# Expert numbers of each block of heads made and released in two halves of eight

**Profile.** The page is one execution under the profiler, slowest core; times in us unless marked ns, Lnnn a source line. Parts: engine busy times, 40 slices in busy tenths (PEclk is TensorE's granted clock), DMA queues, the critical chain, the costliest instruction groups (busy, mean ns, idle before and its releaser), DMA issues.

```text
span 820.1 us, 7020 instructions; the slowest of 8 cores (812.4 to 820.1 us)
## 1 busy us (share of the span) xinstructions
PE 622.6 (76%) x2808; PEld 336.8 (41%) x2808; DVE 338.3 (41%) x526; ACT 141.2 (17%) x200; POOL 205.7 (25%) x163
## 2 busy tenths in 40 slices
PE   8899999999999999999984045565555465466665
PEld 7688666687777767854531011111111111011111
DVE  3532745243212444145459996335334343333200
ACT  3484662322032212011211010000000000000100
POOL 0110011000000001001055748443544544544200
PEclk9899999999999999999997565556656655755799
DMA  8998743788646323999879999999999999999996
GB/s 184 341 318 293 246 165 154 276 296 278 246 157 235 147 103 150 320 342 346 328 244 337 346 343 336 329 343 342 344 318 345 344 342 330 339 342 345 337 334 239
DMA packets 33890, 235.94 MB, mean 288 GB/s; under 512 B 3809, under 2 KB 3937, under 8 KB 5697
## 3 DMA queue, kind: packets, MB, share of 16 engines
q0 software_dynamic: 19168, 137.27, 49.0%
q1 hardware_dynamic: 14546, 98.06, 34.2%
q10 hardware_dynamic: 144, 0.17, 0.1%
HBM read 234.96 MB, written 0.52 MB: 287 GB/s over the span
## 4 chain that ended last, share of the span: by engine, by line
PE 48%; DMA 39%; DVE 5%; issue 3%; POOL 2%; ACT 1%; SPq 1%; another core or an unknown queue 0%; DVEq 0%; POOLq 0%; ACTq 0%
DMA late<-peer_v,vbuf 32%; PE psum L734 6%; DMA ring_more<-peer_v,vbuf 6%; PE psum L672 4%; PE psum L674 3%; PE psum L673 3%; PE psum L706 3%; PE psum L756 3%; PE psum L707 3%; PE psum L708 3%; PE psum L1090 3%; PE psum L689 2%; PE psum L745 2%; PE psum L690 2%; PE psum L691 2%
## 5 line engine op out<-in xcount | busy, mean ns | idle before, releaser
L1090 PE MATMUL psum<-late 128*64 128x512 f32 x232 | 92.9, 946 | 62.7 <-DMA late<-peer_v,vbuf 62.6
L1484 DVE SCALAR_TENSOR_TENSOR ring<-ring,late 128x2048 f32<-128x2048 f32 x37 | 84.3, 2290 | 103.6 <-DMA ring<-peer_u,vbuf 103.6
L1090 PE MATMUL psum<-ring_more,late 128*64 128x512 f32 x128 | 50.4, 931 | 71.3 <-DVE late L1492 44.0
L1109 DVE TENSOR_TENSOR w_parts<-ring,w_parts 128x2048 fp32r<-128x2048 f32 x23 | 53.2, 2313 | 81.2 <-ACT w_parts L456 81.1
L1090 PE MATMUL psum<-ring,late 128*64 128x512 f32 x152 | 52.0, 820 | 40.2 <-DMA ring<-peer_v,vbuf 40.2
L1090 PEld LDWEIGHTS psum<-late 128*64 128x64 f32 x232 | 20.3, 195 | 136.7 <-DMA late<-peer_v,vbuf 104.6
L444 POOL DMA_INDIRECT late<-peer_v,vbuf x29 | 50.9, 1755 | 66.9 <-PE psum L1090 62.6
L706 PE MATMUL psum<-w_parts,act 128*128 128x512 f32 x128 | 52.7, 412 | 5.0 <-DVE act L1189 2.8
L1090 PEld LDWEIGHTS psum<-ring_more,late 128*64 128x64 f32 x128 | 11.0, 193 | 110.3 <-DVE late L1492 50.0
L456 ACT CAST w_parts<-ring 128x2048 fp32r<-128x2048 f32 x24 | 45.6, 1902 | 57.3 <-PE psum L708 19.9
L1484 DVE SCALAR_TENSOR_TENSOR ring_more<-ring_more,late 128x2048 f32<-128x2048 f32 x16 | 36.6, 2290 | 43.2 <-DMA ring_more<-peer_u,vbuf 43.2
(11 more groups left out here) (233 smaller groups left out, 938.5 us busy)
## 6 DMA issues: line engine op xcount, KB each, us to landing
ring<-weights SPq DMA_DIRECT2D x65, 1024.0 KB, 9.1
late<-weights SPq DMA_DIRECT2D x10, 1024.0 KB, 14.5
ring<-x_tok SPq DMA_DIRECT2D x8, 1024.0 KB, 15.9
ring_more<-weights SPq DMA_DIRECT2D x5, 1024.0 KB, 18.8
ring<-x_t SPq DMA_DIRECT2D x3, 1024.0 KB, 21.0
ring<-x_t SPq DMA_DIRECT2D x4, 256.0 KB, 9.3
ring<-weights SPq DMA_DIRECT2D x4, 256.0 KB, 9.3
late<-sub_keys POOLq DMA_DIRECT2D x1, 1024.0 KB, 12.1
```

The source lines that it names most:

```text
L1090: last = nc.tensor.matmul(psum[OWN * e:OWN * (e + 1), H_BANKS[i]], spread[:, b % 2, k], v_rows[:, BLOCK * c:BLOCK * (c + 1)], start=False, ...
L1109: nc.vector.tensor_tensor(w_lo[:, w % 2], buffer(turn_of(m)), w_hi[:, w % 2].bitcast(F32), ALU.subtract).then_inc(s_w_lo, 1)
L1484: nc.vector.scalar_tensor_tensor(out=row, in0=row, scalar=1.0, in1=n2, op0=ALU.mult, op1=ALU.mult, accum_out=dots[:, r:r + 1]).then_inc(s_ ...
```

**Old kernel.**

- three timed runs: 825.2, 825.84, 885.74 us; median 825.84 us
- the profiled execution: 821.81 us
- its span, first to last instruction, slowest core (core 1): 820.1 us
- spans of the eight cores: 812.4 to 820.1 us
- PE busy: 622.6 us (76%)
- DVE busy: 338.3 us (41%)
- POOL busy: 205.7 us (25%)
- ACT busy: 141.2 us (17%)
- moved by DMA: 235.94 MB, 288 GB/s over the span

**Computes.**

```python
q = einsum('td,de->te', x, w_q).reshape(T, 8, 2, 128)
s = einsum('thcd,hckd->thck', q, sub_keys)            # 128 keys for each of two halves
sc, si = top_k(s, 16)
cand = (sc[:, :, 0, :, None] + sc[:, :, 1, None, :]).reshape(T, 8, 256)
top_sc, top_ci = top_k(cand, 16)
i1 = take_along_axis(si[:, :, 0], top_ci // 16, -1)
i2 = take_along_axis(si[:, :, 1], top_ci % 16, -1)
experts = i1 * 128 + i2                               # 16 experts per head and token
gates = softmax(top_sc)
# per token, over 8 heads x 16 experts:
a = gelu(x . expert_u[experts]);  y = sum(gates * a * expert_v[experts])
```

**Modification.** The expert numbers of a block are made in two halves of eight and each half is released by itself. `route` no longer calls `sixteen` on the pair sums. It finds the largest eight and their places, turns these eight into expert numbers and releases them; only then it takes them out of the row, finds the next eight, and turns and releases those. The chain of small operations stands in a new function, `expert_ids`, and runs twice for each block, on half as many columns. `s_experts` now rises twice for each block, and POOL waits for `r // EIGHT + 1` instead of `r // TOPK + 1`. The places of the first eight are searched ahead of `match_replace`, and the copy of the key numbers to float (`idx_f`) stands ahead of the searches. Nothing else changes: the order of the gathers, the places, PE's, ACT's and SP's programs are as before.

```diff
+EIGHT = TOPK // 2
...
-                pool.wait_ge(s_experts, r // TOPK + 1)
+                pool.wait_ge(s_experts, r // EIGHT + 1)
...
+            def expert_ids(b, c):
+
+                c8 = slice(EIGHT * c, EIGHT * (c + 1))
+                link.mark(nc.vector.tensor_single_scalar(place_2[:, 0, c8], place[:, c8], 4, ALU.logical_shift_right))
+                link(nc.vector.tensor_single_scalar(place_2[:, 1, c8], place[:, c8], TOPK - 1, ALU.bitwise_and))
+                link(nc.vector.tensor_copy(place_f[:, :, c8], place_2[:, :, c8]))
+                by_place = [P, 2, EIGHT, TOPK]
+                link(nc.vector.tensor_tensor(picked[:, :, c8], place_f[:, :, c8].unsqueeze(3).broadcast_to(by_place),
+                                             count_up.unsqueeze(1).unsqueeze(1).broadcast_to(by_place), ALU.is_equal))
+                link(nc.vector.tensor_tensor(picked[:, :, c8], picked[:, :, c8], idx_f.unsqueeze(2).broadcast_to(by_place), ALU.mult))
+                link(nc.vector.tensor_reduce(sel[:, :, c8], picked[:, :, c8], AX.X, ALU.add))
+                link(nc.vector.scalar_tensor_tensor(out=expert_f[:, c8], in0=sel[:, 0, c8], scalar=float(NKEYS), in1=sel[:, 1, c8], op0=ALU.mult, op1=ALU.add))
+                nc.vector.tensor_copy(experts[:, TOPK * b + EIGHT * c:TOPK * b + EIGHT * (c + 1)], expert_f[:, c8]).then_inc(s_experts, 1)
+
             def route(b):
...
-                sixteen((pair_sum, pair_cut, top, place))
-
                 link.mark(nc.vector.tensor_copy(idx_f, idx))
-                link.mark(nc.vector.tensor_single_scalar(place_2[:, 0], place, 4, ALU.logical_shift_right))
...
-                nc.vector.tensor_copy(experts[:, c16], expert_f).then_inc(s_experts, 1)
+                for c in range(2):
+                    values = pair_cut if c else pair_sum
+                    c8 = slice(EIGHT * c, EIGHT * (c + 1))
+                    if c:
+                        apart()
+                        link(nc.vector.match_replace(pair_cut, top[:, 0:EIGHT], pair_sum, LOW))
+                    apart()
+                    link(nc.vector.max(top[:, c8], values))
+                    apart()
+                    link(nc.vector.max_index(place[:, c8], top[:, c8], values))
+                    expert_ids(b, c)
```

**Predicted.** The never-stopping DMA gather stream bounds the kernel, so only its start counts: searches 1.36 plus narrower operations 0.81 give 2.2 us, longer routes nothing; 825.84 - 2.2 = 823.6 us, range 819.8 to 827.6.

**Effect.** Run time stayed within half a per cent, down by 0.33%.

The changed kernel takes 822.89 us where the kernel before, timed beside it, takes 825.79 (medians). The ratio is 0.9967, 95% interval 0.9957 to 0.9978: 2.7 us less (1.8 to 3.6), within 2% and clear of noise. Three of the ten executions before (863 to 886 us) and one of those after (865 us) fell in a slower state, and the ratio and its interval leave these out. Forecast was 823.6 us, 2.2 less.

What follows compares the result with a forecast made beforehand.

Steps and rivals of the forecast that it cites:

- The bound and the one-for-one rule: Gather stream to the end: DMA never stops, so an earlier first gather shortens the end nearly one for one.
- The first release: Block 0's first eight expert numbers: released 2.2 us earlier, at about 409.05, first gather at 409.3 on core 1.
- the wide operations: Three 512-wide operations ahead of the first release: 0.42 us each at 256 columns instead of 0.69, 0.81 us less.
- the searches: MAX8 and MAX_INDEX ahead of the first release: 0.58 + 0.53 = 1.11 us instead of 2.47, 1.36 less.
- The second release: Second eight numbers of block 0: 4.0 us behind the first release, at 413.05, 1.8 us later than the single one.
- the cover it was given: Ninth gather, issued at 419.0 behind eight gathers: 6 us of cover after the second release at 413.05.
- Port contention: Rival: DVE work beside POOL delays the first gather's issue 0.4 to 1.0 us; gain 1.2 to 1.8; chance 0.12.
- The cover: Gathers queued ahead of gathers 21 and 34: some 19 us of work hides the longer routes, costed at nothing.
- the slower rival: At gathers 21 and 34, longer routes starve the stream: up to 5.4 us later, 831.2 us at most; chance 0.05.
- The waits at gathers 21 and 34: POOL's waits for dots: longer by some 6 us at gather 21 and some 2 at gather 34.
- the path over the places: Route 1's gates 1.8 us later delay PE's last q tiles, which free places of gathers 12 to 16; cost nothing.
- The test by the remainder: First gather to end of span stays 407 to 410 us; 2 us more would mean the gain was lost.

Runs made afterwards that it cites:

- the later jobs: The changed kernel timed again against the kernel before in two more jobs: ratios 0.9966 and 0.9969.
- the ninth-gather experiment: Changed kernel with 26 idle operations (12 us) on DVE between block 0's first and second release: 2.1 us under the kernel before, ratio 0.9975.
- the kernel with 30 us: Changed kernel with 42 idle operations (30 us) on DVE behind block 2's second release: 17.3 us over the kernel before, ratio 1.0211.
- the changed kernel's second profile: The changed kernel, nothing altered, profiled again in one job with the kernel before: ratio 0.9966 to the kernel before.

**Why the prediction was right, and where it was not.**

**The bound and the one-for-one rule** held within the intervals: the wait ahead of the first gather moved by -5.16, -2.27, +1.65 and +3.70 us, and the time by -4.8, -2.7, +1.4 and +3.5.

**The first release** was put 2.2 us earlier and came 2.27 earlier. Of its terms, the wide operations gave 3 x 0.27 as taken from L1240, and the searches 0.57 + 0.54. The sum of these is 2.17; the other 0.10 is the copy of the key numbers, which the prediction left ahead of the release in both kernels. It now runs in the gap between the pair sums and MAX8, 0.57 us in one kernel and 0.58 in the other, and costs nothing. The 2.7 us of the timing lies above the mechanism's own 1.4 to 2.4, and 822.89 us below its 823.4 to 824.5, but the interval (1.8 to 3.6) holds 2.27, and the later jobs gave 2.8 and 2.5.

**The second release** was put 1.8 us later and came 1.65 later. The ninth gather had the cover it was given, and more: even a wait of 5.4 us beyond it cost nothing.

**Port contention** did not touch the first gather (0.99 us, as before); the third took 1.05 instead of 0.94. Beside uninterrupted 256-wide TENSOR_TENSORs the issue takes 1.11 us (the ninth-gather experiment). None of it shows at the end.

**The cover was mis-sized.** The prediction counted 19 us of queued work ahead of gather 21 and took that as cover. Measured, the stream loses nothing only while gather 21 comes within some 60 us of the first. In the changed kernel it comes 43.8 us after it on four cores and 46.8 to 51.5 on the other four, in each of three profiles. That leaves 16 us on one die and 8 to 13 on the other. The queue itself was counted about right: in the kernel with 30 us it ran dry 471.8 - 406.35 = 65.5 us behind the first gather, 21.7 us behind gather 21's place (43.8) on the undisturbed die; less the restart of 3.8 us that is 17.9, near the 16 measured. Two things were missed. A dry queue needed 3.8 us to flow again, so that work must be issued that much before the queue empties. And one die's cores lose up to 7.7 us around route 1 (last section). The longer routes and the earlier start moved gather 21 from 38.5 to 43.8 us behind the first on the undisturbed die, +5.3 where 3.6 + 2.2 = 5.8 were expected. The conclusion, that the longer routes cost nothing, stood because even 8 us of cover was enough. The price for a lost cover, "up to 5.4 us", was too low by the restart; and "2.5 gathers" as the point from which the slower rival decides should have been nearer to four.

**The waits at gathers 21 and 34.** The wait for a dot should have grown by some 6 us at gather 21 and grew by 1.3; at gather 34 it grew by 1.9 as expected. The reason is ahead of gather 21. In the kernel before, core 5 of the undisturbed die has

```profile
429.22 1.94 POOL L444 DMA_INDIRECT late<-peer_u,vbuf  x1 [0.27 <-issue]
...
438.26 0.94 POOL L444 DMA_INDIRECT ring_more<-peer_u,vbuf  x1 [0.27 <-issue]
448.33 2.24 POOL L444 DMA_INDIRECT ring_more<-peer_v,vbuf  x1 [9.13 <-DVE ring_more L1484]
```

for gathers 15, 20 and 21, and its gather 15 waits for nothing. In the changed kernel gathers 14 and 15 wait 1.97 and 3.30 us for PE to be done with the weight tiles in their places (L735, shown above), and gather 20 comes 32.4 us behind the first instead of 28.4. So most of the delay is spent before the wait for the dot begins. This is the path over the places that the prediction priced at nothing, and it did cost nothing (DMA share 0.97 to 1.01 from 420 to 456). But the row on which the prediction rested it was misread: the profile names no engine of the core for the 3.76 us at 427.15 (remote), PE's last matmuls ahead of it end 2.9 us earlier, at 424.26, and the same gather waits 0.27 us on core 5. They belong to the lateness of core 1's die, on which gather 21 comes 42.1 us behind the first instead of 38.4.

**The test by the remainder** (407 to 410 us from first gather to end) was a bad one across jobs: it read 410.5 to 412.2 in a kernel that had its full gain, since the DMA rate of that job was 335 to 336 instead of 338 GB/s.

**What to carry to other kernels.**

When a long transfer stream ends a kernel and never runs dry, find the one instruction that lets it start and shorten only what stands ahead of it; everything behind may grow by the depth of the queue, less the time that an empty queue takes to restart (here some 16 us on a die that nothing else held up). Release the first pieces as soon as they are enough to keep the queue filled until the next ones come. Compare gaps inside one profile with gaps inside the other, and whole spans only within one job.

**What the runs showed of the hardware.**

- The rate of a saturated gather stream differs by job, 335 to 336 GB/s on the eight cores of one against mostly 336 to 339 in the others at the same DMA share of 0.99, and over 400 us that is more than this whole change.
- An empty gather queue took some 3.8 us from the start of an issue to moving bytes again when the issue fell beside the dots (issue 2.24 us instead of 0.99).
- In every one of the profiles of these two kernels, gather 21 comes later on one die's cores than on the other's, and it isn't always the same die: by 2 to 3.7 us in the kernel before, by 3 to 7.7 in the changed one. On such a core DVE's copy of block 1's key scores starts long after PE has made them. In the changed kernel's second profile, core 7, PE's matmuls L1058 start at 418.22 and last 0.66 us; DVE's row is

```profile
425.93 0.42 DVE L1252 COPY own_x<-psum 128x256 f32<-128x256 f32 x1 [9.26 <-remote]
```

  On core 1 of the other die the same copy waits 2.25 us, for PE. In the kernel before this wait is 3.99 us on such a core. It falls into the time in which the gather stream has just filled the DMA engines: the wait begins 5.6 us behind that core's first gather (411.08) and ends at 14.9. One kernel doesn't have it. With 12 us of idle operations between block 0's releases, DVE comes to this copy 17.8 us behind the first gather; core 3 has

```profile
424.97 0.42 DVE L1252 COPY own_x<-psum 128x256 f32<-128x256 f32 x1 [0.93 <-issue]
```

  and on all eight cores of that profile gather 21 comes 53.7 to 54.0 us behind the first. With block 0 alone in halves the difference of the dies is there in full (4.2 to 7.3 us), with blocks 1 to 3 alone 1.5 to 5.0. So the longer later routes are not what makes it longer; it goes with how DVE's work lies to the start of the stream. What holds the engine stays open. It cost nothing at the end that the timings could show, but it took up to 7.7 of the 16 us of cover.
